# Moving the attention residual of a two-layer transformer step from ScalarE and VectorE to GpSimd

### Which function is being tuned?

```python
def trunk_layer(h, ...):
    z = h @ lw['w_in'] + lw['b_in']
    ...
    mix = jnp.concatenate([y_conv, o_att, y_pool], axis=-1) @ lw['w_out'] + lw['b_out']
    h = layer_norm(ALPHA * h + mix, lw['ln1_g'], lw['ln1_b'])
    h = layer_norm(ALPHA * h + ffn(h), lw['ln2_g'], lw['ln2_b'])
```

### Which lines change?

GpSimd computes `h = in_high + in_low` and then `h = ALPHA * h + b_out` for each of the eight tiles, in both layers, after the first unit's maximum is there (`p_max`). The ScalarE and VectorE instructions that computed the same are gone. GpSimd signals `h_whole`, and VectorE waits for that semaphore where it waited for ScalarE's.

```diff
--- before.py
+++ after.py
@@ -326,7 +326,7 @@
         conv_done, pooled_ready = (ev(n) for n in ("conv_done", "pooled_ready"))
         s_full, s_read, p_max, p_exp, p_ready, t_full, t_out, av_done, o_out = (
             ev(n) for n in ("s_full", "s_read", "p_max", "p_exp", "p_ready", "t_full", "t_out", "av_done", "o_out"))
-        h_scaled, gate_spread = ev("h_scaled"), ev("gate_spread")
+        gate_spread = ev("gate_spread")
         slot_ready, task_ready, route_masks = (ev(n) for n in ("slot_ready", "task_ready", "route_masks"))
         moe_rb, moe_in, xd_zero, scattered = (ctx.enter_context(nc.semaphore(n)) for n in ("moe_rb", "moe_in", "xd_zero", "scattered"))
         x_loaded, y_stored, y_last, lnrow_in = (ctx.enter_context(nc.semaphore(n)) for n in ("x_loaded", "y_stored", "y_last", "lnrow_in"))
@@ -585,6 +585,10 @@
                     pool.dma_start(a["out_pool_p"][l, c], ext[:, c, SEQ:EP]).then_inc(out_state, 16)
                     pool.dma_start(a["out_pool_s"][l, c],
                                    ext[:, c, EP:].rearrange("p (b n) -> p b n", b=NB)[:, :, TB:ES]).then_inc(out_state, 16)
+                pool.wait_ge(p_max, l * U_L + 1)
+                for m in range(KD):
+                    done(nc.gpsimd.tensor_tensor(h[:, m, :], in_parts[0][:, m, :].bitcast(F32), in_parts[1][:, m, :].bitcast(F32), ALU.add))
+                    done(nc.gpsimd.tensor_scalar(h[:, m, :], h[:, m, :], ALPHA, par("bo", l, m), ALU.mult, ALU.add), h_whole)
                 if l == 0:
 
                     pool.wait_ge(z_full, ZI[f"fu1.{NFC - 1}"] + 1)
@@ -873,10 +877,7 @@
                         if j < heads:
                             exp(u - 1, j)
 
-                    if 1 <= u < 1 + KD:
-                        m = u - 1
-                        done(nc.scalar.activation(h[:, m, :], in_parts[0][:, m, :].bitcast(F32), ACT.Identity, bias=par("bo", l, m), scale=ALPHA), h_scaled)
-                    elif 16 <= u < 20:
+                    if 16 <= u < 20:
                         split_high(l, pieces_start[l] + u - 16)
 
 
@@ -1298,15 +1299,10 @@
                         mixed_split_low(l, 0)
                     if u >= 4 and u % 2 == 1:
                         out(u - 4)
-                    if 2 <= u < 2 + KD:
-                        m = u - 2
-                        dve.wait_ge(h_scaled, KD * l + m + 1)
-                        done(V.scalar_tensor_tensor(out=h[:, m, :], in0=in_parts[1][:, m, :].bitcast(F32), scalar=ALPHA, in1=h[:, m, :],
-                                                    op0=ALU.mult, op1=ALU.add), h_whole)
                     if 16 < u <= 20:
                         split_low(l, pieces_start[l] + u - 17)
                 assert entry[0] == (l + 1) * S_L
-                dve.wait_ge(h_scaled, KD * (l + 1))
+                dve.wait_ge(h_whole, KD * (l + 1))
                 for i in range(1, KD):
                     mixed_split_low(l, i)
                 for m in range(KD):
```

### Where does the old version spend its time?

The page is one execution under the profiler, slowest core; times in us unless marked ns, Lnnn a source line. Parts: engine busy times, 40 slices in busy tenths (PEclk is TensorE's granted clock), DMA queues, the critical chain, the costliest instruction groups (busy, mean ns, idle before and its releaser), DMA issues.

```text
span 1878.3 us, 28365 instructions
## 1 busy us (share of the span) xinstructions
PE 1706.2 (91%) x10421; PEld 1460.2 (78%) x10421; DVE 1383.3 (74%) x2244; ACT 967.8 (52%) x1297; POOL 51.5 (3%) x74
## 2 busy tenths in 40 slices
PE   4998888989999999969998889779999999999990
PEld 4996445979999999969974558568888888888880
DVE  7798676477546545577986774568888988888886
ACT  4336655243121222123356663267888888888882
POOL 0000000000000000000000000020000000000002
PEclk8999896989999999989998978889999999999995
DMA  3740011113222222116411110468999999999974
GB/s 155 205 151 25 23 68 46 58 45 101 80 90 79 70 99 79 46 45 174 128 57 46 68 46 30 179 243 337 375 378 383 377 381 376 379 376 378 378 309 162
DMA packets 73301, 329.85 MB, mean 176 GB/s; under 512 B 16114, under 2 KB 29106, under 8 KB 55474
## 3 DMA queue, kind: packets, MB, share of 16 engines
q1 hardware_dynamic: 64530, 301.08, 43.2%
q0 software_dynamic: 6800, 23.38, 3.6%
q10 hardware_dynamic: 1872, 4.06, 0.6%
HBM read 309.70 MB, written 22.85 MB: 177 GB/s over the span
## 4 chain that ended last, share of the span: by engine, by line
PE 76%; DVE 16%; ACT 3%; issue 3%; DMA 1%; POOL 1%; ACTq 0%; DVEq 0%; POOLq 0%; SPq 0%
PE ps L1951 19%; PE ps L1626 18%; PE ps L1880 14%; PE ps L1972 10%; DVE x L1104 3%; PE ps L1771 2%; PE ps L1791 2%; PE ps L1741 1%; PE ps L1592 1%; ACT parena L824 1%; PE ps L1860 1%; DVE w_middle L1040 1%; PE ps L1957 1%; DVE x L1194 1%; PE ps L1753 1%
## 5 line engine op out<-in xcount | busy, mean ns | idle before, releaser
L813 ACT ACTIVATE w_high<-w 128x1024 fp32r<-128x1024 f32 x82 | 87.0, 1061 | 347.9 <-PE ps L1626 168.4
L1951 PE MATMUL ps<-mixed_high,hidden_low 128*128 128x512 f32 x576 | 190.7, 402 | 5.3 <-DVE hidden_low L1498 3.2
L1951 PE MATMUL ps<-h_high,hidden_low 128*128 128x512 f32 (+1 forms) x576 | 161.1, 358 | 0.0
L935 ACT ACTIVATE mixed_high<-w 128x2048 fp32r<-128x2048 f32 x74 | 139.1, 1912 | 6.3 <-DMA w<-in_moe_gu 4.0
L1880 PE MATMUL ps<-h_low,w_high 128*128 128x288 f32 (+1 forms) x656 | 141.6, 297 | 0.0
L1951 PEld LDWEIGHTS ps<-mixed_high,hidden_low 128*128 128x128 f32 x576 | 109.8, 191 | 32.0 <-issue 3.4
L1626 PE MATMUL ps<-hidden_low,w_high 128*128 128x288 f32 x608 | 131.9, 298 | 0.0
L1104 DVE SCALAR_TENSOR_TENSOR x<-uext,par,x 128x512 f32<-128x512 f32 x240 | 124.4, 518 | 8.5
L935 ACT ACTIVATE h_high<-w 128x2048 fp32r<-128x2048 f32 (+1 forms) x72 | 113.4, 1623 | 27.5 <-DMA w<-in_moe_gu 26.8
L824 ACT ACTIVATE parena<-ps 128x512 f32<-128x512 f32 (+4 forms) x136 | 69.8, 514 | 110.1 <-PE ps L1771 36.4
L1880 PE MATMUL ps<-h_high,w_low 128*128 128x288 f32 (+1 forms) x574 | 123.7, 297 | 0.0
(11 more groups left out here) (381 smaller groups left out, 4015.0 us busy)
## 6 DMA issues: line engine op xcount, KB each, us to landing
w<-in_moe_gu SPq DMA_DIRECT2D x61, 2048.0 KB, 8.4
carena<-in_moe_dn SPq DMA_DIRECT2D x48, 1024.0 KB, 7.8
w<-in_split_w SPq DMA_DIRECT2D x82, 512.0 KB, 3.5
w<-in_w_in SPq DMA_DIRECT2D x32, 512.0 KB, 4.4
bias<-in_moe_dn SPq DMA_DIRECT2D x12, 1024.0 KB, 8.8
w<-in_moe_gu_last SPq DMA_DIRECT2D x12, 1024.0 KB, 8.1
parena<-sorted_rows POOLq DMA_DIRECT2D x12, 512.0 KB, 9.9
bias<-in_moe_dn SPq DMA_DIRECT2D x12, 512.0 KB, 10.8
```

Of the source, the lines that this page charges most:

```text
L813: done(nc.scalar.activation(piece_parts[p % 4][0], piece_raw[p % 4], ACT.Copy), w_high)
L935: nc.scalar.activation(up_high[c % 2][:, half], WR[k_ % 3][:, half], ACT.Copy).then_inc(up_high_ready, 1)
L1951: last = M(PS[:, 2 + c % 2, 0:n], x_[:, k, :], w[:, k, :], start=(k == j == 0), stop=(k == KD - 1 and j == 2))
```

### How fast was the old version?

| what | value |
|---|---|
| median of 3 runs | 1881.53 us (1880.34 to 1881.7) |
| profiled execution: time, span | 1879.86 us, 1878.3 us |
| busy TensorE | 1706.2 us (91%) |
| busy VectorE | 1383.3 us (74%) |
| busy ScalarE | 967.8 us (52%) |
| busy GpSimd | 51.5 us (3%) |
| chain that ended last | PE 76%, DVE 16%, ACT 3%, issue 3% |

### Did it help?

The kernel now needs 0.52% more time.

The changed kernel took 1888.44 us (median of 7 runs, 1886.82 to 1891.74) against 1880.34 us for the kernel before beside it (1873.71 to 1882.05). The ratio is 1.0052, with a 95% interval from 1.0038 to 1.0065: it is slower by half a per cent. The forecast was 1879.5 us with a range from 1873.5 to 1886, so the measured time lies above it.

The account below looks back on a forecast made before the run. The prediction took the attention stage to be bounded by hand-overs between TensorE, VectorE and ScalarE, none full. A gain of 1.6 us, perhaps 3, taken as 2, with GpSimd's work hidden, gave 1879.5 us, range 1873.5 to 1886.

Parts of the forecast that it names:

- What the removal is worth: Attention stage, both layers: 24.6 us off ScalarE and VectorE, but only two pieces on the last chain, gains about 1.6 us.
- What GpSimd's work takes: Attention stage: 16 GpSimd operations per layer, estimated at 1 to 1.5 us each, 16 to 24 us per layer.
- That this work is hidden: Attention stage: h is wanted only at the output weights' load, in the second half, so GpSimd's 16 to 24 us should be hidden.
- The rival that the prediction priced: Attention stage: GpSimd and VectorE clash in shared memory, 8 us lost, about 1888 us; slower by over 0.2% had chance 0.22.

### Why was the prediction wrong?

The cause in one sentence: while GpSimd works, some of VectorE's operations stand still until GpSimd's operation has ended (TENSOR_SCALAR on SBUF, and operations with two SBUF inputs), and these waits added 15.3 us to VectorE's busy time, 12 us of it on the chain that sets the end, which is more than the 2.3 us that the relieved engines give back.

- **What the removal is worth: right in size, with a piece overlooked.** The prediction took, from two short pieces on the chain that ended last (0.79 and 0.77 us, both in layer 0), a gain of 1.6 us, perhaps 3, from taking 24.6 us off ScalarE and VectorE. For layer 1 it looked only from 1025 us on and found none among the longest pieces. The chain of the kernel before has a third piece there, 0.77 us of VectorE at 1013.10 us, and the three add up to 2.33 us. With the work left out on all engines the kernel took 1876.78 us against 1879.08 us, a gain of 2.3 us.
- **What GpSimd's work takes: right.** It estimated 16 to 24 us per layer from a fill of 1,024 columns; the trace shows 18.8 us, with 1.415 us for an add and 0.762 us for a scaling of 128 x 576. The Trainium skill (GPSIMD Engine Reference, 3.1), scaled from its figure for 2,048 columns, had given an estimate of 1.3 us for the add; the add in the trace is about a tenth longer.
- **That this work is hidden: wrong, and this step decided.** The prediction argued that h is wanted late, so GpSimd's time would not show, and the sum held no term for it. But h is not GpSimd's only tie to the other engines. A VectorE TENSOR_TENSOR on 128 x 4 numbers that takes 165 ns took 1.23 us, ending with GpSimd's add; the 128x512 weighing rose from a mean of 486 to 656 ns. Ten operations per layer were held, for 0.76 us on average, and eight of the ten lie on the chain that ended last, in both layers. With eight extra adds per layer that nothing uses, and nothing removed, the kernel took 1890.72 us against 1880.15 us.
- **The rival that the prediction priced was the outcome, its price partly by luck.** It let GpSimd and VectorE get in each other's way for 0.2 us in each of 40 larger operations, 8 us in all, and came to 1888 us; 1888.44 us was measured. The size per operation was not right: 20 operations waited, 12 of them on 128 x 4 numbers only, for up to 1.07 us, and the waits sum to 15.3 us, of which 12 us are on the chain. The totals meet partly by chance: the cost was higher than priced, the gain was 2.3 and not 1.6 us, and the kernel before took 1880.34 us and not 1881.53. The mistake was to give this way a chance of 0.22 and to leave it out of the sum, although no row of the kernel before shows the two engines working side by side in the attention stage: GpSimd was idle there, so the profile could not price it.
- **An earlier end of h is not the cause.** With h reported done late, so that the load of the output weights was issued at 240.5 us in layer 0 (237.8 in the kernel before, 214.1 in the changed one), the time was 1889.83 us. With GpSimd's work moved about 14 us earlier, beside a reciprocal and reads of PSUM, the waits fell from 15.3 to 3.2 us and the time was 1879.74 us, level with the kernel before (ratio 1.0000, 0.9989 to 1.0010), though the load was issued earlier still, at 208.9 us.
- **How far the waits explain the time.** The 12 us of waits on the chain, less the 2.3 us given back, would be almost 10 us; by the medians the change costs 8.1 us. TensorE's granted clock is not the reason: at a mean of 0.941 the changed kernel took 1887.45 and 1888.44 us, and the kernel before 1876.46 to 1880.15 us in 18 executions. The test kernels agree with the waits in order, not microsecond for microsecond. With the add replaced by an operation with one input, the change cost 4.6 us, with 6.6 us of waits; with the add doubled it cost 21.5 us, with 29.0 us of waits. The extra adds alone, with nothing removed, cost 10.6 us for 7.7 us of waits, but their executions had a lower clock (0.933 to 0.935); at 0.935 in both kernels about 5.4 us are left. The doubled add had a lower clock too (0.928 to 0.937). Whether the waits themselves bring the clock down is open.

The Trainium skill (SBUF — State Buffer, "Who interferes with whom") says that VectorE's second port pair is shared with GpSimd, that whichever starts first has it for its whole instruction, that VectorE operations in a two-port mode, which copy, cast and tensor_scalar can enter, are blocked, and operations with two SBUF inputs only by a GpSimd operation that reads SBUF. The traces agree in each point that they can show: waits that end with GpSimd's operation (1.23 us for a 165 ns operation), no wait for operations with PSUM inputs (687 ns for 128x512 in the kernel before, 688 in the changed one), and, beside GpSimd fills that read nothing, a held weighing (586 ns) but an unheld TENSOR_TENSOR (165 ns). The other order is there as well: with the work started early, a GpSimd scaling that began at 164.33 us, during a VectorE TENSOR_TENSOR with two SBUF inputs, took 1.12 us where others took 0.75.

### What carries over to other kernels?

Work given to an idle GpSimd is not free: it stops VectorE's TENSOR_SCALAR and CAST operations on SBUF and those with two SBUF inputs, so count GpSimd's busy time against VectorE before counting it as hidden, even where TensorE sets the pace (with 64 extra adds in the feed-forward the kernel took 1898.28 us against 1880.15). Look for stretches where VectorE reads PSUM, takes reciprocals or idles; there the same work left the time level (1879.74 against 1879.08 us). Even there the operations beside it have to be looked at one by one: the adds alone, in the same stretch but without gaps, met two VectorE operations with two SBUF inputs on the chain, and the kernel took 1884.07 us against 1878.32. A quick test is VectorE's busy time: if it does not fall by what was taken off, look for waiting that the trace counts as busy; single operations that end together with GpSimd's show it.

### What was not expected of the hardware?

- A very small VectorE operation can wait as long as a large one: TENSOR_SCALAR on 128 x 4 went from 0.17 to 0.92 us in one place. TENSOR_SCALAR on one column was not held; it ran in 0.15 us beside the same kind of add.
- The trace counts the wait as VectorE's busy time, not as idle time with a releaser, so the views of waits do not name it.
- A GpSimd fill, which reads nothing, holds VectorE too: 29.7 us of fills added 5.5 us to its busy time.
- A RECIPROCAL of 128 x 4 kept its 178 ns in the changed kernel. One of 128x576 kept its 3.75 us where GpSimd's adds were started early and ran beside it.
